# Attention weights in bf16 through SyncE, and a diagonal chunk transposed by its read blocks

### Which function is being tuned?

```
for i in range(DEPTH):                       # 4
    hn = rmsnorm(h, norm_g[i])
    if i < N_A:                              # 2
        mix = gmlp_mixer(hn, a_w_in[i], ..., a_w_out[i])
    else:
        if k_sh is None:
            k_sh, v_sh = split(rmsnorm(h, kv_norm_g) @ w_kv)
        q, gate = split(hn @ b_w_in[j])
        o = stick_breaking(q, k_sh, v_sh)
        mix = (o * silu(gate)) @ b_w_out[j]
    h = h + mix
    h = h + sigmoid(h @ ple_gate_w[i]) * (p[i] @ ple_w[i])
return rmsnorm(h, final_g)
```

### Which lines change?

```diff
+    n_wb = NUNITS - widx["QG", 2]
+    wb_d = nc.dram_tensor("wb", [n_wb * 128, 2048], BF16, kind="Internal").ap()
...
         def weights(key):
-            pe.wait_ge(*at(f"ring{slot_of[key]}", key))
+            pe.wait_ge(*at(f"ring{slot_of[key]}" if key[1] == "a" else f"bring{slot_of[key]}", key))
...
     def gpsimd_program():
+        def convert(i):
+            u = widx["QG", 2] + i
+            pool.dma_start(out=wb_d[i * 128:(i + 1) * 128, :], in_=wts_d[u * 128:(u + 1) * 128, :]) \
+                .then_inc(*done("wb", i, by=16))
...
-        todo = list(wplan)
+        todo = [w for w in wplan if w["key"][1] == "a"]
...
                 if n % 2 == 1:
                     load_next("WUG")
+                if n % 3 == 2:
+                    convert(p * 10 + n // 3)
...
-            while todo and todo[0]["tick"] <= i:
-                load(todo.pop(0))
...
+            if units[2 * m]["diag"] and m % 2 == 1:
+                for ii in (2, 3):
+                    sp.dma_start_transpose(out=AT4[n % AT_RING][:, ii, ii:4, :],
+                                           in_=AA[(4 * n + ii) % (2 * AA_PAIRS)][:, ii * 128:512]) \
+                        .then_inc(*done(at_sem(m), n, by=16))
+            else:
+                sp.dma_start_transpose(out=AT_HALF[n % AT_RING][m % 2], in_=AA_PAIR[m % AA_PAIRS]) \
+                    .then_inc(*done(at_sem(m), n, by=16))
...
+        def load(w):
+            if w["before"] is not None:
+                sp.wait_ge(*released(w["before"]))
+            i, n = w["unit"] - widx["QG", 2], 1280 if w["key"][0] == "PL" else 2048
+            sp.dma_start(out=slot_ap[w["slot"]][:, 0:n], in_=wb_d[i * 128:(i + 1) * 128, 0:n]) \
+                .then_inc(*done(f"bring{w['slot']}", w["key"], by=16))
+
+        todo = [w for w in wplan if w["key"][1] != "a"]
+        sp.wait_ge(*at("wb", n_wb - 1))
         for i, tk in enumerate(ticks):
             u = tk["u"]
+            while todo and todo[0]["tick"] <= i:
+                load(todo.pop(0))
             if u is not None and 0 <= u < n_u and u % 2 == 1:
                 turn(u // 2)
-            for x in tk["pieces"]:
+            for x in (ticks[i - 1]["pieces"] if i >= 1 else []):
                 if x[0] == "hn" and x[1] >= NF0:
                     store(x[1] - NF0, x[2])
```

More of the change, by code:

```diff
@@ L1231, in norm_bit @@
                 inverse_root(x[1])
-        todo = list(wplan)
+        todo = [w for w in wplan if w["key"][1] == "a"]
         def load_next(name):
-            if todo and todo[0]["key"][1] == "a":
+            if todo:
                 load(todo.pop(0))
@@ L1276, in gpsimd_program @@
                     load_next("WVV")
-        assert todo[0]["key"][1] != "a"
+        assert not todo
         def whole(u):
@@ L1356, in turn @@
                 sp.wait_ge(*at("o_acc", n - AT_RING, 0))
-            sp.dma_start_transpose(out=AT_HALF[n % AT_RING][m % 2], in_=AA_PAIR[m % AA_PAIRS]) \
-                .then_inc(*done(at_sem(m), n, by=16))
+            if units[2 * m]["diag"] and m % 2 == 1:
[6 more added lines that the diff above has]
+                    .then_inc(*done(at_sem(m), n, by=16))
         def store(g, k):
```

### Where does the old version spend its time?

One profiled execution on the slowest core, in us unless ns is written; L12 is line 12 of the kernel. 1 busy time (PEld: TensorE's weight loads), 2 busy tenths in 40 slices (PEclk: granted clock), 3 DMA queues, 4 the chain that ended last, 5 costly groups with the idle time before them and its releaser, 6 DMA issues.

```text
span 2617.5 us, 36404 instructions; the slowest of 8 cores (2581.7 to 2617.5 us)
## 1 busy us (share of the span) xinstructions
PE 2118.8 (81%) x9460; PEld 926.8 (35%) x9460; DVE 1637.3 (63%) x2236; ACT 808.7 (31%) x1530; POOL 1120.1 (43%) x1512
## 2 busy tenths in 40 slices
PE   0899999999999999999966686777877677586764
PEld 0344444444444444444422232232332232132321
DVE  0377456845575457643378887766688786776553
ACT  1233033302331134213244433333243343333321
POOL 2132002201220013003277777665577676675563
PEclk9999999999999999999977788787988788788887
DMA  7244444445344533444368689897968879999883
GB/s 178 43 71 70 66 77 79 73 74 84 65 81 73 81 69 69 81 68 70 67 110 137 114 118 131 131 138 113 156 114 140 122 120 126 122 126 131 144 145 95
DMA packets 399989, 266.50 MB, mean 102 GB/s; under 512 B 344752, under 2 KB 347056, under 8 KB 399792
## 3 DMA queue, kind: packets, MB, share of 16 engines
q0 software_dynamic: 52080, 162.22, 39.7%
q1 hardware_dynamic: 347712, 101.95, 24.8%
HBM read 334.03 MB, written 8.39 MB: 131 GB/s over the span
## 4 chain that ended last, share of the span: by engine, by line
PE 59%; DMA 11%; DVE 9%; issue 8%; POOL 7%; ACT 4%; SPq 2%; DVEq 0%; POOLq 0%; ACTq 0%
PE ps L603 9%; PE ps L656 8%; PE ps L633 7%; PE ps L639 7%; PE ps L764 6%; DMA AT_ALL<-HTO 5%; PE ps L669 4%; PE ps L774 4%; DMA AT_ALL<-MISC 4%; POOL SQQ L1221 3%; PE ps L743 2%; PE ps L784 2%; POOL HTO L1301 2%; PE ps L725 2%; SPq L1357 2%
## 5 line engine op out<-in xcount | busy, mean ns | idle before, releaser
L1194 POOL DMA_DIRECT2D RING<-wts x336 | 187.3, 558 | 929.2 <-PE ps L656 218.0
L1301 POOL TENSOR_TENSOR HTO<-BP 128x512 bf16<-128x512 f32 (+1 forms) x480 | 440.2, 923 | 228.0 <-DVE BP L1100 88.0
L904 ACT ACTIVATE ps<-ps 128x512 f32<-128x512 f32 (+3 forms) x640 | 307.1, 516 | 207.4 <-PE ps L725 206.6
L1103 DVE TENSOR_TENSOR_SCAN BP<-ps,BP,CST 128x512 f32<-128x512 f32 x256 | 313.6, 1263 | 44.7 <-ACT ps L904 27.5
L725 PE MATMUL ps<-XK,MISC 128*128 128x512 bf16 (+3 forms) x640 | 227.1, 382 | 136.9 <-DVE BP L1103 51.1
L743 PE MATMUL ps<-AT_ALL,GV 128*128 128x512 bf16 (+3 forms) x640 | 199.5, 399 | 143.8 <-DMA AT_ALL<-HTO 73.8
L1221 POOL TENSOR_TENSOR SQQ<-SQQ 128x512 f32<-128x512 f32 x168 | 221.6, 1319 | 196.2 <-ACT SQQ L836 195.7
L764 PE MATMUL ps<-HTA,RING 128*128 128x512 bf16 x1024 | 287.9, 436 | 10.2 <-DVE HTA L963 5.4
L656 PE MATMUL ps<-XK,RING 128*128 128x512 bf16 x1024 | 229.8, 387 | 11.6 <-DVE XK L1041 11.6
L1100 DVE TENSOR_TENSOR_SCAN BP<-ps,CST 128x512 f32<-128x512 f32 (+3 forms) x256 | 199.1, 807 | 50.2 <-ACT ps L904 47.0
L836 ACT ACTIVATE SQQ<-H 128x512 f32<-128x512 f32 x192 | 120.1, 629 | 211.1 <-POOL SQQ L1221 192.3
(11 more groups left out here) (88 smaller groups left out, 3108.6 us busy)
## 6 DMA issues: line engine op xcount, KB each, us to landing
RING<-wts POOLq DMA_DIRECT2D x240, 512.0 KB, 6.1
RING<-wts POOLq DMA_DIRECT2D x96, 320.0 KB, 5.2
H<-x SPq DMA_DIRECT2D x32, 256.0 KB, 12.5
y<-H SPq DMA_DIRECT2D x32, 256.0 KB, 4.6
AT_ALL<-HTO SPq DMA_TRANSPOSE x240, 4.2
SQQ<-pT POOLq DMA_DIRECT2D x4, 512.0 KB, 8.7
WP<-pT POOLq DMA_DIRECT2D x8, 256.0 KB, 9.8
AT_ALL<-MISC SPq DMA_TRANSPOSE x80, 4.4
```

Source lines behind the costliest of these rows:

```text
L904: act.activation(out=z, in_=z, func=AF.Sigmoid, scale=-float(SCALE)).then_inc(*done("sn_made", u))
L1103: dve.tensor_tensor_scan(out=P3[:, ii, 0:512][:, ::-1], data0=PS[u % Z_RING][:, :], data1=MASK, initial=P3[:, ii, 512:513], op0=ALU.mult, ...
L1194: pool.dma_start(out=slot_ap[w["slot"]][:, 0:n], in_=wts_d[u * 128:(u + 1) * 128, 0:n]) \
L1301: pool.tensor_tensor(out=AA[u % (2 * AA_PAIRS)][:, c0:], in0=before, in1=left, op=ALU.subtract).then_inc(*done("a_made", u))
```

### How long did it take before?

| | us |
|---|---|
| median of 3 runs | 2629.42 (2627.54 to 2640.84) |
| profiled execution | 2618.53 |
| its span, core 3, the slowest | 2617.5 |
| spans of the other cores | 2581.7 to 2607.6 |
| TensorE busy | 2118.8 (81%) |
| VectorE busy | 1637.3 (63%) |
| GpSimd busy | 1120.1 (43%) |
| ScalarE busy | 808.7 (31%) |

### Did it help?

Change in run time: -5.1%.

The changed kernel takes 2498.9 us in the median, the kernel before 2631.5 us beside it on the same chip: a ratio of 0.9486, with an interval of 0.9459 to 0.9513. Executions in which some cores ran at a lower clock than the others occur with either kernel and are left out of every ratio here. The profiled execution took 2499.0 us, its span 2498.0 us, against 2618.5 and 2617.5 us before: 119.5 us less.

A forecast was written before the change was run, and what follows sets the result against it. It took DMA throughput to hold the attention part. The terms -100 - 25 - 8 - 15 + 10 + 3 = -135 us gave 2483 us for a profiled execution, scaled 2493; forecast 2490 us, range 2440 to 2545.

The forecast's parts named there:

- The bound, and its cause: Attention part: DMA throughput more than latency holds it; TensorE waits 136.3 us for AT_ALL, following the 0.88 DMA share.
- Loads as bf16: Attention weight loads: 1.8 us saved of 3.6 per 512 KB unit, 232 us less DMA work over 129 units.
- the rival by which the loads hardly get cheaper: Attention loads keep nearly their cost, only transposes shrink: -31 us, about 2598 us, range 2545 to 2615; chance 0.14.
- The diagonal's second half: Attention transposes: 64 of 8 blocks become two of 2 and 1 blocks, 75 us less DMA work.
- DMA work and share: Attention part: DMA work falls from 1087 to about 780 us, a share of 0.69 in 1130 us.
- What the waits become: TensorE's waits for AT_ALL in attention: a share-to-waits line gave 55 us left, 81 saved; the forecast took -100 us.
- GpSimd without the loads: Attention: 150 load issues and 104.0 us of release waits leave GpSimd's queue; -25 us, bounds 0 and 190.
- Ring loads on the chain: Two weight-load pieces of the last-ending chain, 9.28 and 8.06 us, with half the transfer: -8 us.
- Clock: TensorE in attention: 876 us at clock 0.83 would be 845 at 0.86; half taken, -15 us.
- SyncE's queue (+10): Loads moved to SyncE stand in front of attention transposes and wait for slots: +10 us, bounds 0 and 240.
- The slower rival: SyncE's one queue makes attention transposes wait behind loads and slots: +65 us, about 2695 us; chance 0.07.
- Conversions (+3): 40 conversions in the gMLP part, 5.4 us each by bytes, lift its DMA share from 0.43 to 0.61: +3 us.

The follow-up runs named there:

- diagonal alone: The kernel before with only the diagonal's transposes split, loads still f32 on GpSimd: 2615.4 us, ratio 0.9877.
- the run with DMA work put back: The kernel after plus an unread 320 KB load behind each SyncE load, issued once the previous one landed: 2550.4 and 2551.2 us, ratio 0.9650.
- the control: The kernel after, unchanged, run once more beside later experiments: 2498.7 us, ratio 0.9490.
- the kernel with the whole diagonal: The kernel after with the diagonal's second half transposed whole again, 8 blocks in one DMA: 2502.9 us, ratio 0.9468.
- the fastest version: The kernel after with the attention's bf16 residual copies made by ScalarE instead of VectorE, one tick later: 2481.0 us, ratio 0.9385.

### Why the prediction came out near, point by point

The time, 2498.9 us for 2490 forecast, lies in the forecast's own range. The sum was 15 us too large: -135 us for a profiled execution, where -119.5 were measured. That this hardly shows in the forecast is chance: the 0.4% by which the median stood above the profiled execution before were added to it, and after the two agree (2498.9 and 2499.0).

- **The bound, and its cause**: right, as far as the runs go. With bf16 loads at the same place of GpSimd's queue the waits for AT_ALL fall from 124.4 us (diagonal alone) to 28.0, and the longest landing of a transpose from 22.2 to 9.6 us. That it was the engines' throughput, and not something else about converting loads, is argued from the share and the landing times; the run with DMA work put back doesn't settle it, since it also holds SyncE's queue.
- **Loads as bf16**: 1.83 us per unit for 1.8, from 3.6. The middle was right, and the rival by which the loads hardly get cheaper is out.
- **The diagonal's second half**: 88 and 89 us of DMA work saved for the 75 forecast (57 against the control, which does the same work at a share of 0.66). Of the 19 us of waits that it would save alone, 12 went (18.2 us of attention part in all). Behind the cheap loads it is worth 3.
- **DMA work and share**: this term was mis-sized. 0.62 in the part from 1300 to 2430 us, so 701 us (0.65 and 735 in the control), for 0.69 and 780. The whole transposes are cheaper too: with loads at 1.83 us and 13 us for the stores of y (an estimate, 16 at 0.8), the kernel with the whole diagonal has 68.6% of 1132 us on SyncE's queue, less 241 us of loads (131.6 units) and those 13: 523 us for 320, or 1.63 us each. The 1.88 of the prediction held the 16 stores of y as well; without them it is 1.84.
- **What the waits become**: this step failed in its rule. The line through two points gave 55 us at 0.69; I went to 36 and -100. Measured: 19.7 us and -116.6 (26.6 us in the control). In part that is the smaller share: at the 0.63 that was reached the line gives 2.9%, 32 us. The rest is the line itself. It holds at the upper end, where it was drawn from the same trace (11.0% at 0.88, measured 11.2%), and fails below: the row at 0.71 has 3.0% where the line has 5.5%.
- **GpSimd without the loads**: the size is near, 20.2 us of the attention part for -25, the route is not. ScalarE's wait for GpSimd hardly fell, 86.7 us for 92.6. Between the kernel with loads on GpSimd and the kernel after, 9.5 us are TensorE's own busy time (13.0 against the control), 8.3 us waits for AT_ALL (1.4 against the control), and the rest small waits. It overlaps with the terms for the clock and the waits, so it should not have stood beside them in full.
- **Ring loads on the chain**: wrong as a term. The two pieces are gone from the chain, but TensorE's waits for RING in the attention part of before were 2.7 + 0.7 + 0.3 us in all, so a piece of chain of 9.28 us was never worth 9.28 us, nor half.
- **Clock**: 23.1 us for the same matmuls, forecast 15; 0.87 where I put 0.86.
- **SyncE's queue (+10)**: nothing. A load's issue takes 0.44 us for 0.6, a split transpose 1.19 us, and with 98 us of waits taken from in front of transposes the time stayed. The slower rival falls with it for this kernel. Its way of losing time does exist: in the run with dummy loads, where SyncE waits for a landing ahead of each, the transposes behind come late. The Trainium skill, page "DMA: Bandwidth & Descriptors", section "Queues, rings and completion order", has one ring consumed in order; loads placed ahead of transposes or behind made no difference that these runs can tell.
- **Conversions (+3)**: nothing, by an experiment of their own. Their DMA work was put too high: the share of the gMLP part rose from 0.43 to 0.53 (0.57 in that experiment) and not to 0.61, so 3.1 to 4.3 us each for 5.4.
- **What no term had**: the waits for scans, +19.5 us. That TensorE comes to them sooner is an explanation that no run tests. VectorE is busy 81% of the attention part, not the 88% of the rival; it is no bound by its amount of work, yet 35 us less of it, with the copies well placed on ScalarE, gave 8 and then 18 us.

So the terms that were to be taken from waits, clock and GpSimd hold what was measured: -116.6 - 23.1 + 19.5 + 2.3 (all other idle time) = -117.9 us of attention part, and -1.6 ahead of it. The missed steps were the DMA work that is left, the line, the chain's two pieces, the cost on SyncE, and the addition of terms that overlap.

Open: whether the loads became cheap by the halved bytes or by the conversion that went, where between shares of 0.71 and 0.82 the waits rise, why the scans' waits grow by just 19.5 us, and what holds the 245 us that TensorE is still idle in the attention part of the fastest version.

### What carries over to other kernels?

When a wait for transfers grows with the share of busy DMA engines, cut the engines' work before reordering queues, and don't expect a line: here some 90 us of that work were worth 18 us at a share of 0.88 and 3 us at 0.71. When you put work back to test this, put no wait into the queue along with it. Add up the gains of a part along one engine (its busy time and its waits), since a queue, the clock and a wait often hold the same microseconds. What a freed engine waits for next need not cost anything; a wait whose removal delays the release of a bank can cost more than it gave (30 us here).

### What did the runs show of the hardware?

- A SyncE transpose of two blocks or one takes nearly as long to issue as one of eight, 1195 against 1218 ns in the median; in engine time the split saved 57 to 89 us over 64 transposes.
- A transpose of 8 blocks costs the engines 1.84 us beside loads with a conversion (an estimate from the earlier trace rows, less 13 us for the stores of y) and 1.63 us beside bf16 loads (an estimate too). A spread of 0.03 in the share makes 0.1 us of that difference of 0.2.
- The same work shows a DMA share of 0.63 and 0.66 in two executions of one kernel, with equal times, so a difference in share under some 0.03 says little.
